# Mixer scan of a hybrid decoder: the operands of the decay matmuls grow from 8 to 128 rows, and the bf16 mask product is the first of its bank

### Which function is being tuned?

```python
cs = jnp.cumsum(da, axis=-1)
causal = idx[:, None] >= idx[None, :]
decay = jnp.exp(jnp.where(causal, cs[..., :, None] - cs[..., None, :], -jnp.inf))
cb = jnp.einsum('bclgn,bcsgn->bcgls', cm, bm)
y_diag = jnp.einsum('bcgls,bcgrls,bcsgrp->bclgrp', cb, decay, xs)
...
y_off = jnp.einsum('bclgn,bcgrpn,bcgrl->bclgrp', cm, h_prev, jnp.exp(cs))
```

### What was edited?

The four tiles `csg`, `selh`, `selt` and `negsel` get 128 partitions in place of 8. VectorE sets them to zero at the start, and only rows 0 to 7 are written after that, as before. So every product contracts over 128 rows, 120 of them zeros on both sides. The bf16 mask product changes places with the product of `csg` and `negsel` and now opens the bank.

```diff
-        csg = sb("csg", [8, T + NB], F32R, m)
+        csg = sb("csg", [P, T + NB], F32R, m)
...
-        selh = sb("selh", [8, R, P], F32R, m)
-        selt = sb("selt", [8, 2, P], F32R, m)
-        negsel = sb("negsel", [8, R * P], F32R, m)
+        selh = sb("selh", [P, R, P], F32R, m)
+        selt = sb("selt", [P, 2, P], F32R, m)
+        negsel = sb("negsel", [P, R * P], F32R, m)
...
-                    mm(aux[:, 1], csg[:, cols], negsel[:], start=True, stop=False)
-                    mm(aux[:, 1].rearrange("p (r l) -> p r l", r=R), mbx[:, 1], ident_l, start=False, stop=False)
+                    mm(aux[:, 1].rearrange("p (r l) -> p r l", r=R), mbx[:, 1], ident_l, start=True, stop=False)
+                    mm(aux[:, 1], csg[:, cols], negsel[:], start=False, stop=False)
...
-            af(selh[:], pre[0:8, 0, 4:516].rearrange("p (r c) -> p r c", r=R), ACT.Copy)
-            af(negsel[:], pre[0:8, 0, 4:516], ACT.Copy, scale=-1.0)
-            af(selt[:], pre[0:8, 0, 516:772].rearrange("p (r c) -> p r c", r=2), ACT.Copy).then_inc(s["sel_done"], 1)
+            act.wait_ge(s["zeroed"], 1)
+            af(selh[0:8], pre[0:8, 0, 4:516].rearrange("p (r c) -> p r c", r=R), ACT.Copy)
+            af(negsel[0:8], pre[0:8, 0, 4:516], ACT.Copy, scale=-1.0)
+            af(selt[0:8], pre[0:8, 0, 516:772].rearrange("p (r c) -> p r c", r=2), ACT.Copy).then_inc(s["sel_done"], 1)
...
             nc.vector.memset(pre[:, :, 0:4], 0.0)
+            for t_ in (csg, selh, selt, negsel):
+                nc.vector.memset(f(t_[:]), 0.0)
+            drain().then_inc(s["zeroed"], 1)
```

More of the change, by code:

```diff
@@ L257, in program @@
         bank_free = [sem(f"bank_free{c}") for c in range(NCH)]
-        names = """const_in attc_in x_hi x_ready outs gathered dt_raw dt_abs dt_exp dt_soft cs_hi cs_lo cs_stored tok_ps
+        names = """zeroed const_in attc_in x_hi x_ready outs gathered dt_raw dt_abs dt_exp dt_soft cs_hi cs_lo cs_stored tok_ps
             tok_cp end_ps cd_done dte_arg dte_exp tok_done sel_done pg_ready csg_in scv_in cnew_out cnew_full
```

### What does the profiler show before the change?

The page is one execution under the profiler, slowest core; times in us unless marked ns, Lnnn a source line. Parts: engine busy times, 40 slices in busy tenths (PEclk is TensorE's granted clock), DMA queues, the critical chain, the costliest instruction groups (busy, mean ns, idle before and its releaser), DMA issues.

```text
span 3537.0 us, 54842 instructions
## 1 busy us (share of the span) xinstructions
PE 3310.9 (94%) x20874; PEld 3119.8 (88%) x20874; DVE 2055.0 (58%) x3125; ACT 952.5 (27%) x2420; POOL 1007.8 (28%) x455
## 2 busy tenths in 40 slices
PE   7999999999998799999999889999986999999997
PEld 7889888888887799999999878888874999999997
DVE  7577677676676763343344756666665743333436
ACT  4334334343343221111110234333332311111112
POOL 3222232222221133333333222222210333333331
PEclk9899999999999699999999899999997899999997
DMA  3111111111111012431111222222210111111111
GB/s 109 45 49 45 49 51 45 37 63 45 43 52 43 19 42 83 140 109 46 48 48 47 66 82 84 71 82 73 71 60 6 37 48 43 48 49 48 44 47 54
DMA packets 86339, 200.86 MB, mean 57 GB/s; under 512 B 9416, under 2 KB 47176, under 8 KB 85616
## 3 DMA queue, kind: packets, MB, share of 16 engines
q1 hardware_dynamic: 35552, 139.54, 11.5%
q10 hardware_dynamic: 50592, 58.37, 5.4%
HBM read 166.86 MB, written 39.60 MB: 58 GB/s over the span
## 4 chain that ended last, share of the span: by engine, by line
issue 62%; PE 20%; POOLq 9%; POOL 6%; SPq 1%; DMA 1%; DVE 0%; ACT 0%; ACTq 0%; DVEq 0%
PE jb L353 20%; POOLq L328 9%; POOL wl L329 6%; SPq L301 1%; DMA wraw<-in_wstream 1%; PE aux L527 0%; ACT acc L1001 0%; DVE acc L1465 0%; POOLq L336 0%; POOLq L325 0%; SPq L278 0%; SPq L284 0%; DVE lnq L1469 0%; ACT lnq L989 0%; PE aux L534 0%
## 5 line engine op out<-in xcount | busy, mean ns | idle before, releaser
L326 POOL TENSOR_TENSOR wh<-wraw,one 128x1024 fp32r<-128x1024 f32 x225 | 439.5, 1954 | 2432.1 <-PE jb L353 1690.5
L353 PE MATMUL jb<-xh,wh 128*128 128x344 f32 x2616 | 846.8, 324 | 24.5 <-issue 12.3
L353 PE MATMUL jb<-xl,wh 128*128 128x344 f32 x2616 | 838.2, 320 | 0.0
L353 PE MATMUL jb<-xh,wl 128*128 128x344 f32 x2616 | 837.8, 320 | 0.0
L329 POOL TENSOR_TENSOR wl<-wraw,wh 128x1024 fp32r<-128x1024 f32 x225 | 568.0, 2524 | 32.0
L1281 DVE TENSOR_TENSOR acc<-jb,acc 128x344 f32<-128x344 f32 x504 | 255.6, 515 | 460.4 <-PE jb L353 455.9
L353 PEld LDWEIGHTS jb<-xh,wh 128*128 128x128 f32 x2616 | 494.1, 189 | 31.4 <-issue 20.0
L353 PEld LDWEIGHTS jb<-xl,wh 128*128 128x128 f32 x2616 | 494.0, 189 | 0.1
L353 PEld LDWEIGHTS jb<-xh,wl 128*128 128x128 f32 x2616 | 493.9, 189 | 0.0
L353 PE MATMUL jb<-hh,wh 128*128 128x344 f32 x1536 | 492.3, 320 | 0.0
L353 PE MATMUL jb<-hl,wh 128*128 128x344 f32 x1536 | 490.9, 320 | 0.0
(11 more groups left out here) (263 smaller groups left out, 5190.8 us busy)
## 6 DMA issues: line engine op xcount, KB each, us to landing
wraw<-in_wstream SPq DMA_DIRECT2D x225, 512.0 KB, 3.2
pre<-in_state ACTq DMA_DIRECT2D x16, 512.0 KB, 4.3
out_ssm_s<-pre ACTq DMA_DIRECT2D x16, 512.0 KB, 3.2
kgat<-in_cache_k SPq DMA_DIRECT2D x16, 512.0 KB, 5.2
vgat<-in_cache_v SPq DMA_DIRECT2D x16, 512.0 KB, 6.3
past<-kgat ACTq DMA_DIRECT2D x8, 1024.0 KB, 5.7
past<-vgat ACTq DMA_DIRECT2D x8, 1024.0 KB, 5.7
acc<-in_xT SPq DMA_DIRECT2D x8, 516.0 KB, 7.0
```

The source lines that it names most:

```text
L326: nc.gpsimd.tensor_tensor(wh[slot][:].rearrange("p k m -> p (k m)"), wraw[:, slot].rearrange("p k m -> p (k m)"), one[:].to_broadcast([P, ...
L353: last = mm(jb[:, c, 0:CW], w[slot][:, j * kt + k], x[:, k, cols], start=(k == 0 and p == 0), stop=(k == kt - 1 and p == 2))
```

### What were the times without the change?

| | |
|---|---|
| median of 3 runs | 3538.32 us |
| profiled execution, its own time | 3538.83 us |
| its span in the profile | 3537.0 us |
| TensorE matmul busy | 3310.9 us (94%) |
| TensorE weight load busy | 3119.8 us (88%) |
| VectorE, ScalarE, GpSimd busy | 2055.0, 952.5, 1007.8 us |
| granted TensorE clock, whole run | 0.958 |
| granted clock, 340 to 480 us (mixer) | 0.98 |
| matmuls of L443, L444, L446, L449 | 64, 64, 256, 128 |
| first and last start of L443 | 84.8 and 1131.1 us |

### What was predicted before the run?

TensorE was taken to bound the scan; 49 chunks at 0.48 us give 23.5 us, and the first group and sample products about 3 us, so about 26 us off: 3512 us, between 3504 and 3525.

### Did it help?

Faster: a run takes 0.89% less time than it did.

| | before | changed |
|---|---|---|
| median | 3537.73 us (4 runs, 3537.03 to 3538.99) | 3507.49 us (4 runs, 3504.89 to 3507.98) |
| ratio | | 0.9911, 95% interval 0.9898 to 0.9923 |
| profiled execution, its own time | 3538.83 us | 3507.98 us |
| its span | 3537.0 us | 3506.2 us |
| granted TensorE clock, whole run | 0.958 | 0.958 |

The change takes 30 us off, and the last row says where: 31.8 us between the first and the last chunk head, 0.3 us before them, and from the last head to the end both kernels need the same within 1.3 us (2405.9 and 2407.2 us). The granted clock of the whole run is the same. The head of a chunk is its first stretch of TensorE work, from the first decay or mask product to the first transpose (L443 to L450).

A forecast was written before the change was run, and what follows sets the result against it.

The forecast's parts named there:

- What bounds the scan: In the scan TensorE bounds the kernel, so what it saves at a chunk's head shortens the kernel, except in chunk 0.
- Height against number format: At the mask's weight load in the head, 0.25 us idle is the price of changing between 8 and 128 contracted rows.
- the rival that gave the price to bf16: Idle time at the mask's load belongs to the bf16 format: only some 0.1 us a chunk saved, about 3532 us.
- The size per chunk: Head falls from 1.57 to 1.12 to 1.15 us, saving 0.43; next transpose at 0.11 instead of 0.16 makes 0.48.
- How many chunks count: Seven groups with seven chunks that count, chunk 0 left out: 49 x 0.48 = 23.5 us.
- The rest: Smaller chunks of the first group and the two products for the samples add about 3 us.
- Moving the mask to the front gives nothing by itself.: In the chunk head, putting the mask product first was claimed to save nothing by itself.
- The zeros: Zeros for the padded tiles are written while the input is still loading, and cost nothing.
- The strongest slower case: Full-height operands get less clock; mixer's 1050 us loses 2%, saving gone: near 3560 us; slower by over 0.2%: chance 0.02.

### Why was the prediction right?

The forecast was 3512 us with a gain of 26 us, and the measured time is 3507.49 us with a gain of 30 us. The main cause of the measured outcome: each step of TensorE from a matmul that contracts over few rows (8 and 64 were tried) to one over many (96 and 128), or back, costs 0.14 to 0.17 us, and the padding takes four of them out of each of 64 chunks. In the traces the weights behind such a step are loaded only together with their own matmul; behind a product of 512 columns the load unit idles 0.23 to 0.34 us first. That is shown by a kernel with the padding alone (order as before), which took 3506.2 us, and by kernels that put changes back: one pair a chunk took 3518.5 us, two pairs 3534.6 us, near the 3538 us of the kernel before. Below, the head of a chunk is its stretch from the first decay or mask product (L443) to the first transpose (L450).

The Trainium skill's page "TensorEngine Tiling (Array Packing)", section Tiling Modes, states that changing the tiling mode, and not just the tile, drains TensorE, and lists modes of 128, 64 and 32 rows; its section Performance Considerations names row tiling for a contraction of at most 64 rows. The runs agree with it: products over 96 of the 128 rows beside full ones took 3506.8 us, products over 64 rows 3521.1 us with 0.32 us of idle time ahead of the first load. No trace shows the mode itself.

Point by point:

- **What bounds the scan.** The forecast said TensorE, so that what it saves at a chunk's head shortens the kernel. Right for chunks 1, 2 and 4 to 6 of the eight (counted from 0), which became shorter by 0.61 to 0.72 us.
- **Height against number format.** The forecast read the idle time as the price of height, from a bf16 load in the attention that an fp32 load followed 0.07 us later without a gap. That row speaks only for the step from bf16 to fp32: the bf16 load itself had 0.55 us of idle time, behind products over 64 rows (L610), which fits either reading. The runs decided it for height; the rival that gave the price to bf16 (3532 us) fell, since with bf16 between two fp32 products of full height the time was 3506.2 us.
- **The size per chunk.** The forecast put it at 0.48 us, 0.43 in the head and 0.05 at the transpose behind it; it is 0.62. The head gave 0.50 (1.57 to 1.07 us), 0.07 more than forecast, and the transpose 0.03. The term that was missing, 0.09, is the change of height ahead of the head: from the first of the eight products that stand there (L499) to the head it was 0.98 us and is 0.89. The sum began at the head's first row, whose load shows no idle time in that chunk; the price of the first change stands in the distance to the row ahead.
- **How many chunks count.** The forecast took seven of eight in a group, without chunk 0. The full gain came in five: chunk 3 gave 0.29 us, because TensorE then stood 0.23 us waiting for VectorE's `dm`, and chunk 7 next to nothing (61.25 us to the next group before, 61.23 after, the median), where the wait at the turn to the next group had grown, from 1.04 to 1.74 us in the group read. What ends that wait stays open. This made the sum too large, and the term above too small; the two nearly cancel: 24.4 us in chunks 1 to 6 of seven groups, where 23.5 was forecast for seven chunks of 0.48. That the sum came so near is luck in this respect. Chunk 0 was forecast to give nothing, and its wait grew as expected from 3.4 to 4.0 us in the group read; in three groups some 0.7 us remained all the same, where the stretch at half clock behind this wait lasted 3.4 us in place of 6.8.
- **The rest.** For the first group and the sample products 3 us were forecast. The first group alone gave 5.2 us, part of it by the clock. The head of its chunk 4 ran at half clock in the kernel before (granted 0.50), taking 2.73 us (122.47 to 125.20) behind a wait of 3.44 us; in the changed kernel the head behind the same wait, now 4.12 us, took 1.07 us (119.95 to 121.02), at full clock. The two sample products gave little: chunk 2, which holds them, gained 0.72 us against 0.62. Before the change they stood next to another product of 8 rows and cost no step of their own.
- **"Moving the mask to the front gives nothing by itself."** This step was wrong as written. With tiles of 8 rows the order alone took 3523.3 us, 15 us less than before: the full-height mask then stands beside full-height products, and two of four changes are gone. Only beside the padding is it worth nothing.
- **The zeros.** Forecast as free, and so it was: the first chunk head starts at 84.44 us, 84.77 before.
- **The clock.** The strongest slower case, less clock for full-height operands and 3560 us, did not come: the granted clock of the whole run is 0.958 in both.

### What carries over to other kernels?

When a matmul with few contracted rows stands between full ones, look at the start of the weight loads: where a load starts together with its matmul after 0.2 us or more of idle time, a change of height may be the reason. It is a sign and no proof: with the padding alone the mask's load also started together with its matmul (669.97 and 669.98 us), and nothing was lost; and the change ahead of the head showed mostly in the distance between starts. In this kernel padding with zeros to 96 or 128 rows, or moving products of equal height together, took 0.14 to 0.17 us off for each such change. Count the changes of a loop body, those at both its ends too, and check at each wait behind them whether the time saved comes through: here about a quarter of what was saved in groups 1 to 7 (7 x 8 x 0.62 = 34.7 us, of which some 26.5 arrived) did not come through, mostly because waits became longer. The clock moved too: behind the longer wait at the turn, four of six groups ran some ten matmuls at half clock that had run at full clock before.

### What was not expected of the hardware?

- 96 contracted rows behave as 128 (distance from the head of chunk 5 to the next 7.97 us both), 64 as 8 (8.30 us both, with the mask first in its bank). Where between 64 and 96 the border lies no run here shows.
- The price depends little on what streams: 0.17 us a change with one of the two behind a mask of 512 columns, 0.14 us around two products of 128 columns, 0.16 us between single products of 128 columns, from (8.30 - 7.97) / 2, (8.24 - 7.97) / 2 and (8.61 - 7.97) / 4.
- The products with `xs`, which use 64 columns of weights in place of 128, show the same sign in every kernel: L481's load has at least 0.21 us of idle time ahead of it, and that of L485 behind it 0.17 us. Whether full columns would take it away was not tried.
